# A hybrid attention and convolution block: another order of the work around the tile boundaries, with some operations moved between engines

### What is the reference?

```python
h = rmsnorm(x, g_mix)
bc, cc, vc, q, k, va, gc_pre, ga_pre = split(h @ w_in)      # 3x512 | 512 | 512 | 512 | 1024 | 1024
g_c, g_a = sigmoid(gc_pre + b_gate[:D]), sigmoid(ga_pre + b_gate[D:])
y_c = (bc * causal_conv3(cc * vc, conv_w)) @ w_conv_out
q, k = rope(rmsnorm(q, q_norm)), rope(rmsnorm(k, k_norm))   # per 64-wide half head
p = softmax(mask(q k^T / 8))                                # causal by chunks of 64 positions
o = rmsnorm((p[0] - lam * p[1]) @ va) * (1 - lam_init)      # per head
x = x + (g_c * y_c + g_a * (o @ w_attn_out)) @ w_o
h2 = rmsnorm(x, g_ffn)
gt, up = split(h2 @ w_gate_up)
out = x + (silu(gt) * up) @ w_down
```

### What does the change do?

- `chunk_main`: the convolution groups CV are placed behind the K chain and the Q chain, three of them before the first transposition TK and two before RQ. `chunk_tail` (what of tile j is done in iteration j) now holds CV 9 to 11, all of YQ and all of TQ, placed between the groups of the new `chunk_mix`.
- `chunk_mix`: the attention gate GA of tile j is computed beside AO of tile j, in iteration j+1, two groups ahead of it (before: in iteration j, its result kept in `gateA`). GpSimd's addition of 1 goes; VectorE adds 1 and multiplies in one operation. `h1` gets two buffers, since it is read an iteration longer.
- The first two GC groups of the next tile stand between AO and WO; H2 (the second norm's product) is placed between the later gate groups, two at a time.
- The mask of the last probability tile of each part list: before a memset on GpSimd, now a copy of zeros on ScalarE behind the exponential.
- The sums of squares of x1 are added on GpSimd in place of VectorE.
- First norms: x tile 0 is loaded ahead of the constants, the rotary angles are computed for tile 0 first and for the rest later, NS of a tile goes ahead of NX of the one before. The norms of tile 1 are spread wider.
- `weave`: from iteration 1 on, ON and TO come one and two dense groups later behind OH.
- The last three output blocks (D0, D1, D2 of dc 5 to 7) of the last tile but one are held back and placed in the final iteration around the second norm of the last tile; their weights are loaded once more for that, and x1 of the last tile lies in `kT`.

```diff
 def chunk_main(j):
+    yk, tk = [("YK", j, t) for t in range(4)], [("TK", j, t) for t in range(4)]
+    q = [("Q", j, t) for t in range(4)]
     return [("TB", j, 0),
-            ("K", j, 0), v[0], ("K", j, 1), v[1], ("K", j, 2), v[2], ("K", j, 3), ("RK", j, 0), v[3],
-            ("YK", j, 0), ("YK", j, 1), ("Q", j, 0), ("TK", j, 0), c[0], ("TK", j, 1), c[1],
-            ("YK", j, 2), ("Q", j, 1), ("TK", j, 2), c[2], c[3],
-            ("YK", j, 3), ("Q", j, 2), ("TK", j, 3), c[4], c[5],
-            ("Q", j, 3), ("RQ", j, 0), c[6], c[7],
-            ("YQ", j, 0), ("YQ", j, 1), c[8], ("TQ", j, 0), c[9], ("TQ", j, 1), c[10], ("YQ", j, 2), c[11], ("TQ", j, 2)]
+            ("K", j, 0), v[0], ("K", j, 1), v[1], ("K", j, 2), v[2], ("K", j, 3), v[3], c[0], ("RK", j, 0),
+            yk[0], yk[1], c[1], c[2], c[3], tk[0], q[0], yk[2], tk[1], c[4], q[1], yk[3], tk[2], c[5], q[2], c[6], tk[3],
+            q[3], c[7], c[8], ("RQ", j, 0)]
 def chunk_tail(j):
-    return [("YQ", j, 3), ("TQ", j, 3)]
+    return [[c[9], yq[0], yq[1]], [c[10], tq[0]], [c[11], tq[1], yq[2], yq[3]], [], [tq[2]], [tq[3]]]
 def chunk_gates(j, xj):
     for dc in range(8):
-        out += [("GC", j, dc), ("CO", j, dc)]
+        out.append(("CO", j, dc))
+        if dc < 6:
+            out.append(("GC", j, dc + 2))
...
+        if xj >= 0 and 2 <= dc < 6:
+            out += [("H2", xj, 2 * dc - 4), ("H2", xj, 2 * dc - 3)]
+    return out
+def chunk_mix(j):
+    out = [[("GA", j, 0)], [("GA", j, 1)]]
     for dc in range(8):
-        out += [("GA", j, dc)]
-        if xj >= 0:
-            out.append(("H2", xj, dc))
+        out.append([("AO", j, dc)] + ([("GA", j, dc + 2)] if dc < 6 else []))
...
-    for dc in range(8):
-        out += [("D0", j, dc), ("D1", j, dc), ("D2", j, dc)]
-    return out
+    return out + chunk_down(j, 0, 5 if j == NST - 2 else 8)
...
# weave
+    late = min(it, 1)
-                    chain.extend([(1, ("OH", it, u // 4)), (1, ("ON", it, u // 4)), (2, ("TO", it, u // 4))])
+                    chain.extend([(1, ("OH", it, u // 4)), (1 + late, ("ON", it, u // 4)), (2 + late, ("TO", it, u // 4))])
...
# whole_order
     for t in range(4):
-        out += [("NS", 0, t), ("NX", 0, t), ("N", 0, t)]
+        out.append(("NS", 0, t))
+        if t >= 1:
+            out += [("NX", 0, t - 1), ("N", 0, t - 1)]
...
-                dense += mix[:1] + tail[:1] + mix[1:3] + tail[1:] + mix[3:]
-                dense += gates
+            for n in range(10):
+                dense += (mix[n] if it >= 1 else []) + (tail[n] if n < len(tail) else [])
+            dense += [("GC", it, 0), ("GC", it, 1)] + wo + chunk_gates(it, it - 1)
         else:
-            dense += mix + [("XS", it - 1, 0), ("XR", it - 1, 0)] + [("H2", it - 1, dc) for dc in range(8)]
+            dense += sum(mix, []) + wo + chunk_down(it - 2, 5, 6) + [("XS", it - 1, 0)] + chunk_down(it - 2, 6, 7)
+            dense += [("XR", it - 1, 0)] + [("H2", it - 1, dc) for dc in range(8)] + chunk_down(it - 2, 7, 8)
...
# GpSimd
-                elif kind == "GA":
-                    ...
-                    nc.gpsimd.tensor_scalar(out=gateA[:, i, :], in0=scrU[:, i % 2, 0:T], scalar1=1.0, ...)
-                elif kind == "S":
-                    ...
-                            nc.gpsimd.memset(Pb[64:128, k % 4, :, m:m + 64], 0.0).then_inc(sm["pm"], 1)
+                elif kind == "WO" and i >= 1:
+                    po.wait_ge("xsq", 8 * j + i + 1)
+                    po.wait_ge("xa", 7 * j + i - 1)
+                    nc.gpsimd.tensor_tensor(out=scrM[:, 0, :], in0=scrM[:, 0, :], in1=scrM[:, 1 + i % 2, :], op=ALU.add)
...
# ScalarE
                 elif kind == "GA":
-                    ac.wait_ge("mx", 8 * j + 7 + i % 2)
-                    if i >= 2:
-                        ac.wait_ge("ga", 8 * j + i - 1)
-                    nc.scalar.activation(out=scrU[:, i % 2, 0:T], in_=bank(*key)[:], func=AF.Tanh, ...)
+                    if i >= 3:
+                        ac.wait_ge("am", 8 * j + i - 2)
+                    else:
+                        ac.wait_ge("rq", 24 * min(j + 2, NST) - 8)
+                        ac.wait_ge("bg", NFC * j)
+                    nc.scalar.activation(out=scrM[:, i % 3, :], in_=bank(*key)[:], func=AF.Tanh, ...)
...
+                        if is_last:
+                            ac.wait_ge("ex", k + 1)
+                            nc.scalar.copy(out=Pb[64:128, k % 4, :, w - 128:w - 64], in_=zer[64:128]).then_inc(sm["mk"], 1)
...
# VectorE
                 elif kind == "AO":
-                    ve.wait_ge("ga", 8 * j + i + 1)
+                    ve.wait_ge("ta", 8 * j + i + 1)
+                    nc.vector.scalar_tensor_tensor(out=scrM[:, i % 3, :], in0=scrM[:, i % 3, :], scalar=1.0, in1=bank(*key)[:],
+                                                   op0=ALU.add, op1=ALU.mult).then_inc(sm["ao"], 1)
+                    ve.wait_ge("ao", 8 * j + i + 1)
                     ve.wait_ge("mx", 8 * j + i + 1)
-                    nc.vector.tensor_tensor(out=scrM[:, i % 2, :], in0=bank(*key)[:], in1=gateA[:, i, :], op=ALU.mult)
-                    ve.wait_ge("ao", 8 * j + i + 1)
-                    nc.vector.tensor_tensor(out=mixT[:, i, :], in0=scrM[:, i % 2, :], in1=mixT[:, i, :], op=ALU.add)
+                    nc.vector.tensor_tensor(out=mixT[:, i, :], in0=scrM[:, i % 3, :], in1=mixT[:, i, :], op=ALU.add)
...
# SyncE, at the start
-            nc.sync.dma_start(out=cst[:], in_=cst_d).then_inc(sm["cst"], 16)
             for t in range(4):
+                if t == 1:
+                    nc.sync.dma_start(out=cst[:], in_=cst_d).then_inc(sm["cst"], 16)
                 nc.sync.dma_start(out=x_tile(0, t), in_=x_d[t * 128:(t + 1) * 128, :]).then_inc(sm["xs%d" % t], 16)
```

More of the change, by code:

```diff
@@ L36 @@
 TWO_PI = 2.0 * math.pi
+SG_SINE = (11, 18, 29, 36)
 NW = 6
@@ L78, in chunk_ffn, with chunk_down @@
         out += [("G", j, fi), ("U", j, fi)]
-    for dc in range(8):
-        out += [("D0", j, dc), ("D1", j, dc), ("D2", j, dc)]
-    return out
+    return out + chunk_down(j, 0, 5 if j == NST - 2 else 8)
+def chunk_down(j, lo, hi):
+    return [(d, j, dc) for dc in range(lo, hi) for d in ("D0", "D1", "D2")]
 def norm_in(dense, j, at, step):
@@ L159, in whole_order @@
     for t in range(4):
-        out += [("NS", 0, t), ("NX", 0, t), ("N", 0, t)]
-    out += chunk_main(0)
+        out.append(("NS", 0, t))
+        if t >= 1:
+            out += [("NX", 0, t - 1), ("N", 0, t - 1)]
+    out += [("NX", 0, 3), ("N", 0, 3)] + chunk_main(0)
     for it in range(NST + 1):
         dense = []
[L164 to L167, removed]
+        mix = chunk_mix(it - 1) if it >= 1 else []
+        wo = [("WO", it - 1, dc) for dc in range(8)] if it >= 1 else []
         if it < NST:
             tail = chunk_tail(it)
-            gates = chunk_gates(it, it - 1)
-            if it >= 1:
-                dense += mix[:1] + tail[:1] + mix[1:3] + tail[1:] + mix[3:]
-                dense += gates
-            else:
-                dense += gates[:1] + tail[:1] + gates[1:3] + tail[1:] + gates[3:]
-        else:
-            dense += mix + [("XS", it - 1, 0), ("XR", it - 1, 0)] + [("H2", it - 1, dc) for dc in range(8)]
+            for n in range(10):
+                dense += (mix[n] if it >= 1 else []) + (tail[n] if n < len(tail) else [])
+            dense += [("GC", it, 0), ("GC", it, 1)] + wo + chunk_gates(it, it - 1)
+        else:
+            dense += sum(mix, []) + wo + chunk_down(it - 2, 5, 6) + [("XS", it - 1, 0)] + chunk_down(it - 2, 6, 7)
+            dense += [("XR", it - 1, 0)] + [("H2", it - 1, dc) for dc in range(8)] + chunk_down(it - 2, 7, 8)
         if it >= 1:
@@ L180, in whole_order @@
         if it + 1 < NST:
-            at = len(dense) - (46 if it >= 1 else 4)
-            dense = norm_in(dense, it + 1, at, 5 if it >= 1 else 2)
+            at = len(dense) - 46 if it >= 1 else 1
+            dense = norm_in(dense, it + 1, at, 5 if it >= 1 else 3)
             dense += [("CJ", it + 1, 0)] if it + 1 >= 2 else []
@@ L195, in whole_order @@
         late = [(n - 1, x) for n, x in late if n > 1]
-        if e[0] == "AO" and e[1] == 0 and e[2] == 0:
+        if e[0] == "GA" and e[1] == 0 and e[2] == 0:
             place += [("XL", n, 0) for n in range(NXR)]
@@ L233, in halves_of, with turn @@
     return []
+def turn(kind, j, i):
+    return NST if kind in ("D0", "D1", "D2") and j == NST - 2 and i >= 5 else j
 def bank_freed(kind, j, i):
@@ L352 @@
 SEMS = ("cst", "su", "sg", "pi", "cs", "csj", "pe_d", "pe_s", "pe_p",
-        "sqx", "xn", "zs", "z", "kt", "v", "cu", "tg", "ta", "xsq", "rb", "tf", "ex", "oe", "osq", "sin", "lam",
+        "sqx", "xn", "zs", "z", "kt", "v", "cu", "tg", "ta", "xsq", "rb", "tf", "ex", "mk", "oe", "osq", "sin", "lam",
         "rx", "h1", "rq", "y", "tb", "cv", "mx", "ao", "am", "x1", "xa", "xq", "h2", "gs", "bg", "out", "oc", "on",
```

(60 more changed lines are left out.)

110 lines of the change are left out of this document (38 added, 72 removed).

### What does the profiler show before the change?

How to read it: one execution, slowest core, us unless ns; L and a number is a source line. 1 busy time by engine, 2 the same in 40 slices (tenths; PEclk the granted TensorE clock), 3 DMA queues, 4 the chain that set the end, 5 groups by cost and what they waited for, 6 DMA issues and landing times.

```text
span 2638.1 us, 48323 instructions; the slowest of 8 cores (2615.9 to 2638.1 us)
## 1 busy us (share of the span) xinstructions
PE 2287.1 (87%) x17024; PEld 1178.9 (45%) x17024; DVE 1084.1 (41%) x2277; ACT 1028.2 (39%) x1693; POOL 418.9 (16%) x516
## 2 busy tenths in 40 slices
PE   3777798668999699987999789997899988999889
PEld 1233343333444254543555445554455544555344
DVE  4436433255343633345333553325433254222442
ACT  3143233122443154343544335444455444655210
POOL 3325031050202220040100402004020040200000
PEclk9678899879999899998999899999999999999989
DMA  7953689834345253544335343352433534323634
GB/s 179 175 129 92 195 186 225 226 119 160 128 141 181 80 176 129 163 137 143 114 127 177 106 146 110 121 177 98 153 105 120 166 110 136 97 89 114 209 118 156
DMA packets 121915, 376.94 MB, mean 143 GB/s; under 512 B 13520, under 2 KB 14416, under 8 KB 121552
## 3 DMA queue, kind: packets, MB, share of 16 engines
q1 hardware_dynamic: 112896, 341.86, 39.4%
q0 software_dynamic: 8784, 31.99, 7.9%
HBM read 339.19 MB, written 66.58 MB: 154 GB/s over the span
## 4 chain that ended last, share of the span: by engine, by line
PE 65%; DVE 13%; DMA 10%; issue 6%; ACT 4%; POOL 1%; DVEq 1%; SPq 1%; ACTq 0%; POOLq 0%
PE bank L661 19%; PE bank L628 13%; PE bank L668 9%; PE ob L694 8%; PE sc L679 5%; PE bank L614 4%; DMA wS<-wblk 3%; DMA wsc<-wS 2%; PE bank L645 2%; DMA xr<-xT 2%; DMA out<-xr 2%; PE bank L633 2%; DVE scrM L974 1%; DVE scrU L958 1%; PE bank L639 1%
## 5 line engine op out<-in xcount | busy, mean ns | idle before, releaser
L661 PE MATMUL bank<-h,wS 128*128 128x512 bf16 x2816 | 655.4, 384 | 15.3 <-DVE h L997 11.1
L790 ACT ACTIVATE Pb<-sc 128x768 bf16<-128x768 f32 (+3 forms) x576 | 516.5, 951 | 298.2 <-PE sc L679 298.1
L628 PE MATMUL bank<-h,wS 128*128 128x512 bf16 x1792 | 467.7, 412 | 21.6 <-DMA wS<-wblk 13.0
L661 PEld LDWEIGHTS bank<-h,wS 128*128 128x128 bf16 x2816 | 268.6, 99 | 306.6 <-issue 32.8
L694 PE MATMUL ob<-Vs,Pb 128*128 128x129 bf16 x4224 | 338.2, 222 | 8.5 <-ACT oS L795 6.1
L668 PE MATMUL bank<-big,wS 128*128 128x512 bf16 x1408 | 325.1, 380 | 9.6 <-DMA wS<-wblk 7.8
L694 PEld LDWEIGHTS ob<-Vs,Pb 128*128 128x128 bf16 x4224 | 265.0, 99 | 107.1 <-issue 19.5
L628 PEld LDWEIGHTS bank<-h,wS 128*128 128x128 bf16 x1792 | 180.8, 105 | 234.6 <-issue 98.7
L1002 DVE SCALAR_TENSOR_TENSOR scrM<-scrM,bank 128x512 f32<-128x512 f32 x176 | 120.8, 686 | 374.3 <-ACT scrM L783 374.3
L574 POOL MEMSET Pb<- 64x128 bf16 x128 | 25.5, 200 | 1516.2 <-ACT Pb L790 1514.4
L783 ACT ACTIVATE scrM<-bank 128x512 f32<-128x512 f32 x176 | 105.0, 597 | 316.2 <-PE bank L661 316.0
(11 more groups left out here) (123 smaller groups left out, 1853.2 us busy)
## 6 DMA issues: line engine op xcount, KB each, us to landing
wS<-wsc SPq DMA_DIRECT2D x427, 512.0 KB, 3.8
wS<-wblk POOLq DMA_DIRECT2D x61, 512.0 KB, 10.7
wsc<-wS SPq DMA_DIRECT2D x61, 512.0 KB, 10.1
xr<-xT SPq DMA_DIRECT2D x64, 256.0 KB, 5.2
x1s<-big SPq DMA_DIRECT2D x64, 256.0 KB, 5.2
xr<-x1s SPq DMA_DIRECT2D x64, 256.0 KB, 4.0
out<-xr SPq DMA_DIRECT2D x64, 256.0 KB, 3.9
xs<-x SPq DMA_DIRECT2D x26, 512.0 KB, 4.5
```

Of the source, the lines that this page charges most:

```text
L628: ins = nc.tensor.matmul(bank(*key)[:], lhsT=w_(hf, j, o + k), rhs=h1[:, k, :], start=(k == 0), stop=(k == 7))
L661: ins = nc.tensor.matmul(bank(*key)[:], lhsT=w_(H_GU + i, j, o + k), rhs=h2[:, k, :], start=(k == 0), stop=(k == 7))
L790: nc.scalar.activation(out=Pb[:, k % 4, :, 0:w], in_=sc[k % 2][:, :, 0:w], func=AF.Exp, scale=0.125).then_inc(sm["ex"], 1)
```

### How long did it take before?

| what | value |
|---|---|
| time, median of 3 runs | 2628.66 us (2627.39 to 2743.07) |
| the profiled execution's own time | 2639.19 us |
| its span, slowest core | 2638.1 us |
| spans of the 8 cores | 2615.9 to 2638.1 us |
| mean granted TensorE clock of the slowest core | 0.937 of full speed |
| busy: PE (matmul) | 2287.1 us, 87% of the span |
| busy: DVE (VectorE) | 1084.1 us, 41% |
| busy: ACT (ScalarE) | 1028.2 us, 39% |
| busy: POOL (GpSimd) | 418.9 us, 16% |
| memory read, written | 339.19 MB, 66.58 MB |

### What happened to the run time?

Change in run time: -6.7%.

The changed kernel takes 2454.33 us (median), the kernel before 2629.03 us: the ratio is 0.9335, with a 95% interval of 0.9314 to 0.9356. The time lies inside the stated range of 2410 to 2545 us, 11 us under the forecast of 2465 us. In some executions of every kernel one half of the chip (cores 0 to 3 or 4 to 7) was granted a lower clock and took longer; the ratios leave these executions out, and the lines in the experiments are all of core 4, whose mean granted clock in them was 0.940 to 0.963.

A forecast was written before the change was run, and what follows sets the result against it. The prediction took TensorE to bound the kernel, its idle time lying at the boundaries. Covered waits 160, start 15, last norm 10 and clock 35, less 55 for new waits, gave 165 us: 2465 us predicted, range 2410 to 2545.

The forecast's parts named there:

- the prediction's first sentence: Whole kernel: TensorE bounds it, without gaps inside a tile, nearly all its idle time at boundaries behind chains on other engines.
- The step that failed: Tile boundaries: independent groups of about 1.9 us cover each wait as long or longer, saving four fifths of 200 us, 160 us.
- WO behind the last mix: First WO group after the last mix: two GC groups placed before it cover a wait of 28.3 us, longest 4.0 us.
- The clock: Groups behind TensorE stalls: half clock costs 1.7 us each; some 20 such groups saved give 35 us.
- The start: First norms: four steps each idle TensorE 4.67 us; overlapping them and computing fewer angles first gives about 15 us.
- The last norm: Last norm: the held-back output blocks fill TensorE's idle time there, perhaps 10 us.
- The new waits: Against the gain: DMA weight casts for the first two tiles and 128 mask copies in ScalarE's queue, 55 us off.
- the prediction's way to the other side: Boundaries: GA's tanh and sums waiting for GpSimd delay ScalarE's exponentials, about 10 us each, giving 2690 us; chance of slower 0.02.
- the three waits: Boundaries: transposing normalised K and Q 90.0 us, attention output 81.3, first WO group 28.3; 160 of 200 us saved.

### Why was the prediction right in its range, and where its steps were off?

**The main cause.** The kernel is 6.6% faster (ratio 0.9335) because TensorE stands idle less at the tile boundaries, at the start and at the last norm: in the profiled executions 125.7 us less idle time, and 58.4 us less busy time for the same 17024 matmuls, since the clock granted to TensorE rose from 0.937 to 0.964 of full speed. The idle time before three kinds of short or late groups (the transpositions of normalised K and Q and of the attention output, and the first WO group) fell by 138 us. That the idle time at the boundaries bounds the kernel was the prediction's first sentence, and it held.

**The step that failed: that each wait is closed by the groups placed into it, on its own account.** The prediction called these groups independent and gave them 160 of 200 us, by comparing the longest waits with the length of the groups. The total came close: 199.8 us of idle time before the three kinds of groups became 61.8 us, 138 us less. The reasoning did not hold. With the convolution groups put behind the K and Q chains alone, the wait for K and Q tiles fell by 52 us and the time by 0.2%. Core 4 then waited for VectorE for 227 us in all, where it had been 230 us: the wait had moved and not shrunk. With the attention output's transposition put later as well, its wait fell too, from 95 to 28 us, all waits for VectorE were 177 us, and the time was 1.7% less. In the changed kernel they are 110 us. The same convolution order, taken out of the changed kernel, costs 3.5%. A convolution group is not free filling: each block of 128 channels, three groups, brings VectorE seven operations, and VectorE is the engine on which the chains hang. That these operations are why the wait moved is the reading that the rows suggest; no run took them away alone.

What filled the boundary was TensorE work that asks nothing more of VectorE: the eight attention gate groups per tile, 64 matmuls, moved there from the dense part. With these groups and the attention branch's output groups kept but placed behind the Q chain, the kernel lost 2.2% again (interval 1.1 to 3.3%), and the wait for K and Q tiles rose from 3.3 to 39.7 us; with the output groups alone between the chain's steps, in the kernel before with the new order and the later transposition, it was 30.8 us. Around one boundary (first K of tile 5 to last AO of tile 4) TensorE is now busy for 78.3 of 87.3 us, where it was for 68.3 of 86.1 us.

**WO behind the last mix.** Predicted as closed by two convolution gate groups (GC) placed in front of it. The wait fell from 28.3 to 2.5 us; with these groups put back behind WO it returned at 15.2 us only, and the time rose by 0.5%. So they close about half of it. What closes the other half was not tested; the gate groups beside AO are the likely part.

**The clock, 35 us predicted, 58 us between the profiled executions.** This term was too small, by 23 us. Part of that is the one core that was profiled as the slowest before: over the six cores of each profile that have all their matmuls on record, the mean busy time fell by 49 us (2275.1 to 2226.3 us), 14 us more than predicted. A group of eight matmuls of 512 columns took 3.57 us behind an idle stretch, at a granted clock of 0.50, and 1.89 us undisturbed, at 1.00: the two levels, 1.2 and 2.4 GHz. The prediction counted 20 such groups saved; by the 1.68 us between the two, 49 to 58 us would be 29 to 35 of them, as an estimate. The Trainium skill, "TensorE: Matmul & The Clock Gate", Part 1, says that idleness halves the clock and that activity releases it; these rows agree.

**The start, 15 us predicted.** The idle time before the first tile's norm transpositions fell from 39.5 to 27.0 us, 12.5 us, with the gaps between the four going from 4.67 us to 1.4 to 2.3 us. The norms of the second tile gave another 10.4 us (16.4 to 6.0 us) that the prediction did not count.

**The last norm, 10 us predicted.** There the waits for the sums, the spread scale and the first product were 16.5 us in all (7.4, 2.8 and 6.3), and are 3.7 us (2.1 and 1.6): 12.8 us. With the blocks not held back, 13.5 us of these waits came back on core 4 and 0.5% of time. Before the first product of the other tiles another 4.8 us went.

**The new waits, 55 us predicted.** 53 us came, as what is left over: 138 + 12.5 + 10.4 + 12.8 + 4.8 less the 125.7 us by which idle time fell. They are not where the prediction put them. Waits for weights were 37.5 us before and 30.8 us after. The mask copies on ScalarE were no cost that could be measured: with masks and sums of squares on their old engines the ratio to the kernel before was 0.9345, in place of 0.9335. Nor did the attention's own matmuls wait longer, as in the prediction's way to the other side, where the gate's tanh holds up the exponentials: 18.9 us, 20.7 us before. What came are groups that wait for a PSUM bank: 17.4 and 15.4 us behind VectorE's convolution (scrU), and 21.4 us behind ScalarE's copy of the transposed K (kT). That copy stood in ScalarE's queue behind squares of the attention output, which waited 5.3 to 5.6 us for VectorE each of the four times on core 4.

The terms as measured give 184 us, by the two profiled executions (2638.1 - 2454.0); the medians are 174.7 us apart, against 165 us predicted. The new waits are what was left over, so that the terms add up proves nothing. That the forecast came within 11 us owes something to luck, to errors that cancel: the three waits gave 22 us less than said, the clock 14 to 23 us more, and norms that the prediction did not count 15 us more.

**What stays open.** Order and late transposition (1.7%), the gate groups' places (2.2%), the GC groups and the held-back blocks (0.5% each) were each measured in one surrounding, and such shares do not add up, as the convolution order shows (0.2% or 3.5%). Which other part of the change makes the order worth so much more was not separated. The new start was not run alone; by the first sum of squares of tile 0 the changed kernel is 32 us ahead (280.5 against 312.5 us on core 4), the kernel with only order and late transposition 12 us (300.9 us).

### What carries over to other kernels?

Before work is put into a wait as filling, ask what it asks of the engine that the wait hangs on. Work that needs the same engine can move the wait to the next operation in that engine's queue, as here, where 52 us less of one wait left 227 of 230 us of waits for that engine; look at all waits of the stretch together, and not at the one that was aimed at. And where two waits stand in a row behind one engine, an experiment with only one of them covered can show nothing, though the cover is needed (0.2% when the order was added alone, 3.5% when it was taken out of the full change): undo it in the full change as well.

### What did the runs show of the hardware?

Small VectorE operations took up to seven times as long beside GpSimd's (1.30 against 0.19 us). The chain behind K and the chain behind Q are the same eight operations on 128x32 values. VectorE in the kernel before, on core 4, first at K, then at Q:

```profile
1790.74 1.30 DVE L823 SCALAR_TENSOR_TENSOR ss<-ss 128x32 f32<-128x32 f32 x1
1792.15 1.30 DVE L825 SCALAR_TENSOR_TENSOR ss<-ss 128x32 f32<-128x32 f32 x1
...
1825.77 0.19 DVE L823 SCALAR_TENSOR_TENSOR ss<-ss 128x32 f32<-128x32 f32 x1
1826.07 0.19 DVE L825 SCALAR_TENSOR_TENSOR ss<-ss 128x32 f32<-128x32 f32 x1
```

GpSimd at the same time:

```profile
1790.74 1.26 POOL L553 TENSOR_TENSOR scrZ<-scrZ,tabs 128x512 f32<-128x512 f32 x1
1792.14 1.26 POOL L557 TENSOR_TENSOR scrZ<-scrZ,rot 128x512 f32<-128x512 f32 x1
...
1822.29 1.39 POOL L557 TENSOR_TENSOR scrZ<-scrZ,rot 128x512 f32<-128x512 f32 x1
```

At K the two VectorE operations shown last as long as the GpSimd operations beside them, 1.30 against 1.26 us; at Q, when GpSimd had ended at 1823.7 us, each takes 0.19 us. The whole chain takes 7.6 us at K (1785.85 to 1793.45) and 2.2 us at Q. The Trainium skill, "SBUF — State Buffer", "SBUF: two separate sides", says that the two engines share a pair of ports as an exclusive lock, held for a whole instruction, and that a VectorE operation with two SBUF inputs contends with a GpSimd operation that reads SBUF; these rows agree. That this lengthens the wait at the boundary, since the rotation of K runs on GpSimd beside the chain, is likely and not shown: no run here took that rotation away.
